# A hybrid decoder layer on eight cores: banks of the recurrent units, four tokens, padded rows

## The edit

T0 goes from 1088 to 1084. Even cores then have 1212 columns (halves A 604, B 608), odd ones 1095 (A 583, B 512) and NP 1081. In the recurrent units the banks of the second z product are lent until its copy into U is done; its last tap is then computed from U in SBUF, by a new function that ScalarE calls between the third and the fourth tanh of the unit before. The conditioning blocks move from ahead of the gate products to behind the first two of them (with one block: behind the second). Rows of y and of the stored residual x1s are padded to 16 columns of 4 bytes, and half B begins at such a boundary.

```diff
-T0 = 1088
+T0 = 1084
+NROW = (NMAX + 15) // 16 * 16
...
-        self.nb = 512 if role else n // 2
+        self.nb = 512 if role else (n // 2 + 15) // 16 * 16
         self.na = n - self.nb
-        sb = self.sb = (self.na + 1) // 2 * 2
+        nh = max(self.na, self.nb)
+        sb = self.sb = (nh + 1) // 2 * 2
+        row_b = self.row_b = (self.na + 15) // 16 * 16
...
# TensorE, z(u):
-            self.lend(b, 3, (c.c0, (u, j)))
+            if j:
+                self.lend(b, 3, (c.lu, (u, 1, "s" if ph == "M" else "p")))
+            else:
+                self.lend(b, 3, (c.c0, (u, 0)))
...
# TensorE, gates(u, blocks):
                 ins.then_inc(c.gate.sem, c.gate.count((u, gi, j)))
                 self.lend(b, 3, (c.tg, (u, gi, j)))
+                if gi and j >= 2 - blocks:
+                    self.ada_step()
...
# TensorE, lru:
             if u + 1 < g.nu:
-                self.ada_step(g.ada_n[u])
-                self.gates(u + 1)
+                self.gates(u + 1, g.ada_n[u])
...
# ScalarE, unit_evict(u):
-            if u > 1:
-                self.wait_ge(c.tuu, u - 2)
-            self.act(c.c0, (u, j), xc[:, j, 0:n], c.ps(b, n), AF.Identity, scale=..., bias=...)
+            if j == 0:
+                if u > 1:
+                    self.wait_ge(c.tuu, u - 2)
+                self.act(c.c0, (u, 0), xc[:, 0, 0:n], c.ps(b, n), AF.Identity, scale=..., bias=...)
+
+    def unit_tap(self, u):
...
+        self.wait_ge(c.lu, (u, 1, "p"))
+        ins = self.e.activation(out=xc[:, 1, 0:npr], in_=U[:, 1, 3:3 + npr], **tap)
+        if ph == "M":
+            self.wait_ge(c.lu, (u, 1, "s"))
+            us = U[:, 1, 3 + npr:3 + npr + 176].rearrange("p (s t) -> p s t", s=SEQS)
+            ins = self.e.activation(out=xc[:, 1, npr:n].rearrange(...), in_=us[:, :, 3:11], **tap)
+        ins.then_inc(c.c0.sem, c.c0.count((u, 1)))
...
# ScalarE, unit_gates(u, tap), after each tanh:
+                if tap is not None and gi == 0 and j == 0:
+                    self.unit_tap(tap)
...
# ScalarE, lru:
-                self.unit_gates(u + 1)
+                self.unit_gates(u + 1, u + 2 if u + 2 < g.nu else None)
...
# SyncE, stores and loads of the residual and of y:
-            self.store(("x1", hf, k), hw.x1_d[k, :, c0:c0 + n], o[:, k, 0:n])
+            self.store(("x1", hf, k), hw.x1_d[k, :, r0:r0 + n], o[:, k, 0:n])
-            self.load("x1b%d" % k, x1b[:, k, 0:g.nb], hw.x1_d[k, :, g.na:g.n])
-        y0 = g.na - g.halo
+            self.load("x1b%d" % k, x1b[:, k, 0:g.nb], hw.x1_d[k, :, g.row_b:g.row_b + g.nb])
+        y0 = g.row_b
```

More of the change, by code:

```diff
@@ L62, in __init__ @@
         snb = self.snb = up64(2 * n) // 2
-        self.nb = 512 if role else n // 2
+        self.nb = 512 if role else (n // 2 + 15) // 16 * 16
         self.na = n - self.nb
-        sb = self.sb = (self.na + 1) // 2 * 2
-        sbb = self.sbb = up64(2 * self.na) // 2
+        nh = max(self.na, self.nb)
+        sb = self.sb = (nh + 1) // 2 * 2
+        sbb = self.sbb = up64(2 * nh) // 2
+        row_b = self.row_b = (self.na + 15) // 16 * 16
+        assert row_b + self.nb <= NROW
         spf = self.spf = (NP + 1) // 2 * 2
@@ L120, in __init__ @@
         self.halves = {
-            "A": dict(c0=0, n=self.na, npr=self.na, halo=self.halo, y0=0),
-            "B": dict(c0=self.na, n=self.nb, npr=npr - self.na, halo=0, y0=self.na - self.halo),
+            "A": dict(c0=0, n=self.na, npr=self.na, halo=self.halo, row=0),
+            "B": dict(c0=self.na, n=self.nb, npr=npr - self.na, halo=0, row=row_b),
         }
@@ L181, in __init__ @@
         self.w_fdn = di("w_ffn_down", [3, 8, 128, 16, 256])
-        self.y = do("y", [16, 128, NMAX])
+        self.y = do("y", [16, 128, NROW])
         self.o_pool_p = do("o_pool_p", [128, 8, 15])
@@ L190, in __init__ @@
         self.o_fconv_s = do("o_fconv_s", [128, 96, SEQS, 2])
-        self.x1_d = nc.dram_tensor("x1s", [16, 128, NMAX], F32, kind="Internal").ap()
+        self.x1_d = nc.dram_tensor("x1s", [16, 128, NROW], F32, kind="Internal").ap()
         sb = lambda n, s, dt: st.enter_context(nc.sbuf_tensor("sb_" + n, s, dt))
@@ L204, in __init__ @@
         self.fix = sb("fix", [128, 2, 16], F32)
-        self.rstd = sb("rstd", [128, NMAX], F32)
+        self.rstd = sb("rstd", [128, NROW], F32)
         self.stl = sb("stl", [128, 16, SEQS, 3], F32)
@@ L524, in z, with gates @@
                 ins.then_inc(c.z.sem, c.z.count((u, j)))
-            self.lend(b, 3, (c.c0, (u, j)))
+            if j:
+                self.lend(b, 3, (c.lu, (u, 1, "s" if ph == "M" else "p")))
+            else:
+                self.lend(b, 3, (c.c0, (u, 0)))
         c.freed["z", u] = (c.z, (u, 1))
-    def gates(self, u):
+    def gates(self, u, blocks=0):
         c, g = self.c, self.g
@@ L974, in unit_evict, with unit_gates @@
                          c.ps(b, NSAMP, npr).rearrange("p (s t) -> p s t", s=SEQS), AF.Copy)
-            if u > 1:
-                self.wait_ge(c.tuu, u - 2)
-            self.act(c.c0, (u, j), xc[:, j, 0:n], c.ps(b, n), AF.Identity, scale=c.cv(CV_WLC + 48 + ch + j),
-                     bias=c.cv(CV_BLC + ch + j))
-    def unit_gates(self, u):
+            if j == 0:
+                if u > 1:
+                    self.wait_ge(c.tuu, u - 2)
+                self.act(c.c0, (u, 0), xc[:, 0, 0:n], c.ps(b, n), AF.Identity, scale=c.cv(CV_WLC + 48 + ch),
+                         bias=c.cv(CV_BLC + ch))
+    def unit_tap(self, u):
+        c, g = self.c, self.g
+        ph, blk, n, npr = g.unit(u)
+        s, ch = u % 2, 2 * blk + 1
+        U = c.f32v(g.o_u, 2, g.su)
+        xc = c.f32v(g.o_xc + s * 2 * 4 * g.sn, 2, g.sn)
+        tap = dict(func=AF.Identity, scale=c.cv(CV_WLC + 48 + ch), bias=c.cv(CV_BLC + ch))
+        if u > 1:
+            self.wait_ge(c.tuu, u - 2)
+        self.wait_ge(c.lu, (u, 1, "p"))
[3 more added lines that the diff above has]
+            us = U[:, 1, 3 + npr:3 + npr + 176].rearrange("p (s t) -> p s t", s=SEQS)
+            ins = self.e.activation(out=xc[:, 1, npr:n].rearrange("p (s t) -> p s t", s=SEQS), in_=us[:, :, 3:11], **tap)
+        ins.then_inc(c.c0.sem, c.c0.count((u, 1)))
+    def unit_gates(self, u, tap=None):
         c, g, hw = self.c, self.g, self.hw
@@ L1035, in lru @@
         self.unit_evict(0)
+        self.unit_tap(0)
         self.front_end(0)
         self.unit_evict(1)
+        self.unit_tap(1)
         self.unit_gates(0)
@@ L2186, in norm @@
         h = g.halves[hf]
-        n, c0 = h["n"], h["c0"]
+        n, c0, r0 = h["n"], h["c0"], h["row"]
         o = c.f32v(g.o_oa if hf == "A" else g.o_ob, 16, g.sb)
@@ L2397 @@
         n = OWNS[hf]
+        g = Geo(hf)
+        yy = np.concatenate([yy[0:g.na - g.halo], yy[g.row_b:g.row_b + g.nb]], axis=0)
         y_p[b, hf * T0:hf * T0 + n] = yy[0:n]
```

## The computation

```python
h = rmsnorm(x, g_pre1) * (1.0 + scale1) + shift1        # scale, shift from silu(c) @ w_ada
z = h @ w_in                                            # 2048 -> 1024 + 2048 + 2048 + 2048
u_pool, u_lru, g_pool, g_lru = jnp.split(z, ...)
xc = u_lru conv (width 4, depthwise, causal) + b        # 3 earlier tokens of each channel
r = sigmoid(xc @ w_rg + b_rg)                           # 8 diagonal blocks of 256 x 256
i = sigmoid(xc @ w_ig + b_ig)
a = exp(-8 * r * softplus(-lam))
h_t = a_t * h_{t-1} + sqrt(1 - a_t^2) * i_t * xc_t      # scan over the tokens
merged = sigmoid(g_pool) * (y_pool @ w_pool_up) + sigmoid(g_lru) * (y_lru @ w_lru_up)
x = x + gate1 * rmsnorm(merged @ w_out, g_post1)
up = h2 @ w_ffn_up                                      # 2048 -> 12288, conv of width 3
x = x + gate2 * rmsnorm((gelu(gate) * value) @ w_ffn_down, g_post2)
```

## Baseline

| | |
|---|---|
| measured time | 2251.12 us, median of 3 (2248.98 to 2251.74) |
| profiled execution | 2252.0 us; span of its slowest core (core 4) 2250.4 us |
| even cores 0, 2, 4, 6 | 2247.5, 2248.6, 2250.4, 2248.4 us |
| odd cores 1, 3, 5, 7 | 2237.8, 2234.1, 2240.1, 2239.9 us |
| core 4: TensorE, VectorE, ScalarE busy | 2085.2 (93%), 972.9 (43%), 769.2 us (34%) |
| core 4, 300 to 400 us: TensorE, VectorE, ScalarE | 96.67, 79.38, 68.73 us |
| core 4, 200 to 300 us: the same | 93.18, 94.80, 91.05 us |
| core 5, 400 to 500 us: the same | 93.16, 96.86, 94.49 us |
| core 4, TensorE idle before gate products, whole span | 12.7 us, of it 10.9 released by ScalarE |
| core 5, the same | 20.8 us, of it 19.3 released by ScalarE |
| core 4, chain that ended last | TensorE L386 85%, DMA of w_ada 6%, issue 3%, VectorE 2%, ScalarE 2% |

### Profiler output for the unedited kernel

One profiled execution on the slowest core, in us unless ns is written; L12 is line 12 of the kernel. 1 busy time (PEld: TensorE's weight loads), 2 busy tenths in 40 slices (PEclk: granted clock), 3 DMA queues, 4 the chain that ended last, 5 costly groups with the idle time before them and its releaser, 6 DMA issues.

```text
span 2250.4 us, 37777 instructions; the slowest of 8 cores (2234.1 to 2250.4 us)
## 1 busy us (share of the span) xinstructions
PE 2085.2 (93%) x14906; PEld 1129.6 (50%) x15200; DVE 972.9 (43%) x1998; ACT 769.2 (34%) x1091; POOL 138.1 (6%) x265
## 2 busy tenths in 40 slices
PE   1359999999999999999999999999999999999995
PEld 0234445455555555555555555555555555555554
DVE  0527997511111112165776664200057766561004
ACT  2328995310000001355455544201144444441001
POOL 0000100000000000000000000000000000000000
PEclk8569999999999999999999999999999999999998
DMA  9987997355565656888998777877677999769973
GB/s 231 189 140 122 145 151 137 74 98 100 113 110 96 110 97 137 177 218 155 183 194 137 124 133 129 171 131 132 123 138 157 168 168 157 136 126 203 181 127 104
DMA packets 60983, 321.89 MB, mean 143 GB/s; under 512 B 7040, under 2 KB 11648, under 8 KB 28800
## 3 DMA queue, kind: packets, MB, share of 16 engines
q0 software_dynamic: 37584, 262.68, 68.4%
q1 hardware_dynamic: 23216, 56.69, 7.6%
HBM read 558.82 MB, written 23.20 MB: 259 GB/s over the span
## 4 chain that ended last, share of the span: by engine, by line
PE 86%; DMA 7%; issue 3%; DVE 2%; ACT 2%; SPq 0%; DVEq 0%; POOL 0%; ACTq 0%; POOLq 0%
PE ps_all L386 85%; DMA sb_w<-w_ada 6%; ACT sb_R L836 1%; DVE sb_R L1377 1%; DMA sb_R<-xm 1%; DVE sb_R L1380 1%; DMA sb_w<-w_in 0%; PE ps_all L444 0%; PE ps_all L419 0%; DVE sb_R L1617 0%; SPq L2261 0%; ACT sb_R L1205 0%; ACT sb_stl L836 0%; DVEq L342 0%; DVE sb_wsm L1377 0%
## 5 line engine op out<-in xcount | busy, mean ns | idle before, releaser
L386 PE MATMUL ps_all<-sb_R,sb_w 128*128 128x512 bf16 (+3 forms) x13796 | 1983.7, 303 | 25.1 <-DVE sb_R L1377 4.0
L386 PEld LDWEIGHTS ps_all<-sb_R,sb_w 128*128 128x128 bf16 x14080 | 1080.6, 98 | 924.2 <-issue 29.3
L836 ACT ACTIVATE sb_R<-ps_all 128x480 f32<-128x480 f32 (+5 forms) x364 | 196.3, 573 | 684.3 <-PE ps_all L386 658.9
L1380 DVE SCALAR_TENSOR_TENSOR sb_R<-sb_R,sb_cvec 128x128 f32<-128x128 f32 (+3 forms) x528 | 330.3, 673 | 30.6 <-ACT sb_R L836 22.9
L1377 DVE TENSOR_TENSOR sb_R<-sb_R 128x608 f32<-128x608 f32 (+7 forms) x163 | 165.7, 1024 | 147.6 <-ACT sb_R L836 136.5
L836 ACT ACTIVATE sb_R<-sb_R 128x608 f32<-128x608 f32 (+5 forms) x184 | 166.8, 927 | 57.2 <-DMA sb_R<-xm 45.1
L836 ACT ACTIVATE sb_R<-ps_all,sb_cvec 128x608 f32<-128x608 f32 (+2 forms) x168 | 155.3, 926 | 20.5 <-PE ps_all L386 16.2
L836 ACT ACTIVATE sb_stl<-ps_all 128x608 f32<-128x608 f32 (+1 forms) x58 | 39.1, 675 | 354.4 <-PE ps_all L386 354.4
L1377 DVE TENSOR_TENSOR sb_wsm<-sb_wsm,sb_stl 128x608 f32<-128x608 f32 x55 | 43.3, 788 | 226.6 <-ACT sb_stl L836 226.6
L1377 DVE TENSOR_TENSOR sb_R<-sb_R,sb_rstd 128x608 f32<-128x608 f32 (+2 forms) x120 | 107.2, 910 | 29.5 <-ACT sb_rstd L836 28.5
L1380 DVE SCALAR_TENSOR_TENSOR sb_rstd<-sb_rstd,ps_all 128x1216 f32<-128x1216 f32 x8 | 11.4, 1422 | 249.2 <-PE ps_all L386 249.2
(11 more groups left out here) (65 smaller groups left out, 549.3 us busy)
## 6 DMA issues: line engine op xcount, KB each, us to landing
sb_w<-w_ffn_up POOLq DMA_DIRECT2D x96, 1024.0 KB, 10.5
sb_w<-w_ada POOLq DMA_DIRECT2D x48, 1024.0 KB, 16.1
sb_w<-w_ffn_down POOLq DMA_DIRECT2D x48, 1024.0 KB, 9.9
sb_w<-w_in POOLq DMA_DIRECT2D x28, 1024.0 KB, 10.7
sb_w<-w_out POOLq DMA_DIRECT2D x16, 1024.0 KB, 10.3
sb_R<-xm SPq DMA_DIRECT2D x4, 2432.0 KB, 39.9
sb_R<-xm SPq DMA_DIRECT2D x32, 304.0 KB, 11.3
x1s<-sb_R SPq DMA_DIRECT2D x32, 304.0 KB, 10.6
```

The source lines that it names most:

```text
L386: ins = self.e.matmul(self.c.ps(b, c1 - c0, c0 - groups[0][0]), lhsT=lhsT, rhs=rhs[:, c0:c1], start=first, stop=last)
L836: self.e.activation(out=out, in_=in_, func=func, **kw).then_inc(signal.sem, signal.count(key))
L1380: self.e.scalar_tensor_tensor(out=out, in0=in0, scalar=scalar, in1=in1, op0=op0, op1=op1).then_inc(signal.sem, signal.count(key))
```

## On the chip

Run time stayed within half a per cent, down by 0.25%.

| | before | after |
|---|---|---|
| measured time, median | 2251.66 us (18 runs) | 2246.69 us (18 runs) |
| even cores, median span | 2249.4 us | 2242.8 us |
| odd cores, median span | 2238.6 us | 2235.4 us |

The ratio is 0.9975, with a 95% interval of [0.9967, 0.9983]: 0.25% faster, about 5.6 us. Some executions of either kernel are disturbed on one half of the chip and take up to several hundred us longer; the ratio and all spans leave them out, the medians of the first row do not. The spans of before are the medians over 17 executions beside the experiments, those of after over the 12 of this comparison; in these two sets of runs the kernel before differed by somewhat under 1 us.

A forecast was written before the change was run, and what follows sets the result against it. Both core kinds were taken as bound by TensorE almost everywhere. Even: 2250.4 - 6.4 - 1.4 = 2242.6; odd: 2240.1 + 5.9 - 2.5 = 2243.5, slowest; measured times lie about 1 us over the span: 2244.8 us, range 2240 to 2250.

The forecast's parts named there:

- A column costs 0.41 ns a step, four of them 6.4 us on an even core: z products: 0.41 ns a column from two widths; four columns less over 3920 steps save an even core 6.4 us.
- The odd cores rise by 5.9 us: Odd cores gain four columns in those steps, lose them in 320 steps of prompt units: 5.9 us more.
- The even core wins 0.2 us in each of 7 units: Recurrent units, even core: earlier banks could return 0.6 us, VectorE's work leaves 0.2 a unit, 1.4 us over 7.
- The odd core wins 2.5 us over 15 units: Recurrent units, odd core: 0.2 to 0.3 us less between a prompt unit's z products, main units fill VectorE; 2.5 us.
- The odd cores become the slowest, at 2243.5 us: Program end: odd cores at 2240.1 + 5.9 - 2.5 = 2243.5 us, even ones at 2242.6 us.
- The late tap as the way to slower: Moved tap reaches VectorE late: half of 1.25 us in each of the odd core's 16 units, 2257 us; slower 0.05.
- The tap costs ScalarE 1.25 us as before: Recurrent units: the moved tap keeps its 1.25 us on ScalarE and lands just before VectorE wants it.
- The padded rows: nothing waits for them: Padded rows: nothing waits for them, so the sum has no term for them.

The follow-up runs named there:

- the variant with the longest period: The changed kernel with the second product's last tap read from PSUM again, banks held by it, blocks still between gate products: ratio 0.9976 to the kernel before.

## Afterwards

### Why the prediction came out near the time, and where its steps failed

The main cause of the measured outcome is the four columns that the even cores gave up. An even core sets the end before and after. With T0 = 1084 and everything in the recurrent units as before (only the rows of y and x1s padded), the kernel ran at 0.9975 of the old time, exactly what the whole change gives; with T0 = 1088 and the new order of the units it ran at 1.0007. The forecast was 2244.8 us; the median is 2246.69. That it came so near is partly luck: the forecast was added up from the odd cores, 2243.5 us, which in fact ended at 2235.4, and it holds because the even cores, which set the time, had been put only 0.9 us below.

- **A column costs 0.41 ns a step, four of them 6.4 us on an even core: right.** With the columns alone the even cores fell from 2249.4 to 2243.2 us, by 6.2; with the new order in both kernels the same columns were worth 7.8 (2250.6 to 2242.8), and the intervals are about 3 us wide to either side. The price came from z products of 1216 and of 1091 columns, and it held in the halves as well, where a step of half A is 512 and 92 columns wide: on core 4 of the changed kernel a matmul of 92 columns takes 204 ns in the mean and one of 96 takes 206. The z products of core 4 went from 16.61 to 16.56 us for 32 steps of four columns less, 1.6 ns a step. The Trainium skill, "TensorE: Matmul & The Clock Gate", section "Back-to-back issue gap", gives N / 2.4 + 2.5 ns for a lone matmul of N columns at the full clock, by which four columns are 1.7 ns, an estimate; by that rule the trace agrees.
- **The odd cores rise by 5.9 us: too much.** The columns alone raised them by 3.4 us in the old order (2238.6 to 2242.0) and by 4.2 in the new one (2231.2 to 2235.4). Behind the recurrent units the count holds: from the first product behind the last gate products to the end, the mean of the four odd cores of a profiled execution went from 1706.6 to 1713.4 us in the old order and from 1708.1 to 1712.9 in the new one, 6.7 and 4.7 us more. Ahead of it they were 3.2 and 1.2 us quicker, where the sum had let four columns more in the main units cancel four less in the prompt units. Those stretches are not bound by TensorE's columns alone, and what the 1.2 to 3.2 us consist of stays open.
- **The even core wins 0.2 us in each of 7 units: it won almost nothing.** With 1084 tokens, five units took 117.0 us in the old order and 116.8 in the new one; of the five, four became 0.2 us longer (23.16 to 23.33 us) and one 0.9 shorter (24.39 to 23.50). The step that failed is the place of the blocks, which the sum put at nothing. With early banks but the conditioning blocks left ahead of the gate products, five units took 115.2 us: the early banks, with the tap that moves for them, gain 0.4 us a unit, more than the 0.2 forecast, and the place of the blocks takes 0.3 back. Between the products they stand ahead of gate products that ScalarE already waits for, 0.40 us twice a unit, and the next tanh and VectorE behind it wait too.
- **The odd core wins 2.5 us over 15 units: mis-sized, it was 7.4.** With the new order alone the odd cores went from 2238.6 to 2231.2 us. The gap between z products of a prompt unit was forecast to go from 6.1 to 5.8 us; it went from 6.19 to 5.62, since the third tanh starts 4.31 us after the z products (263.17 to 267.48) where 4.6 was counted. With the old number of tokens a prompt unit took 21.00 us in the old order and 20.34 in the new one, about 5 us in eight units. The sum also left out the waits for conditioning weights: 5.3 us a core before (mean of the four odd cores of the profiled execution), 3.1 with the new order alone, 2.7 after the whole change. The two make up about 7 of the 7.4 us. In the main units nothing was won, as forecast: 21.1 us before, 21.2 after.
- **The odd cores become the slowest, at 2243.5 us: wrong.** They ended 7 us ahead of the even ones. The time followed the even cores, whose slowest went from 2250.6 to 2244.6 us (median of the slowest even span of each execution), by 6.0 where 7.8 was forecast; most of the missing 1.8 us are the 1.4 of the units. The time lies 1.5 us over the span, where the text of the sum says about 1 and its numbers use 1.3. The slowest even span and this distance make 2246.1 us, 1.3 over the forecast; the median of all 18 runs lies another 0.6 higher.
- **The late tap as the way to slower: it did not come.** On core 5 the tap of 1.28 us runs behind the third tanh (268.54 to 269.82); VectorE begins the first tile of that unit at 269.51, and the tap of the second has ended before VectorE reaches it.
- **The tap costs ScalarE 1.25 us as before: wrong in the main units.** There it is now two instructions, 1.28 us for the prompt and 0.48 for the sample tokens, where one of 1.37 was. On core 4 the next instruction begins 1.57 us after the tap's start (301.29 to 302.86) and began 1.24 us after it before (297.06 to 298.30), 0.3 us more in each main unit. Whether this cost time was not tried by itself.
- **The padded rows: nothing waits for them. Not shown.** With T0 = 1088, where they move addresses on the odd cores only, the kernel is as fast as before, but those cores do not set the time. At T0 = 1084 every run has them, so what they give or cost the even cores is not separated from the columns; that the count for the columns alone gave 6.4 us and 6.2 were measured speaks against a large part.

With 1084 tokens the new order is worth 6.6 us to the odd cores, and neither half of it gives much alone. With the blocks ahead and early banks, odd cores end at 2241.6 us; with the blocks behind and banks held by the tap, at 2242.5; with neither at 2242.0; with both at 2235.4. A block behind a gate product fills TensorE's wait only if the bank of the next product is free when the block ends; with the bank held by the tap, that product waits another 1.00 us, and a prompt unit takes 21.3 us in place of 20.3. The Trainium skill, "PSUM — Partial Sum Buffer", section "PSUM bank collisions raise a hardware error", says why the wait cannot be dropped: TensorE may not write a bank that ScalarE is reading. No run here shows what would follow.

### What to carry to other kernels

When cores share the work unevenly, price a column from two widths of the same product and move tokens until both kinds of core end together; here the count was 6.4 us on the cores that set the end, and 6.2 and 7.8 were measured in two pairs of kernels. A change of order that helps only the core that ends early is worth nothing by itself: all four variants with 1084 tokens ran at 0.9971 to 0.9976, while their odd cores ended anywhere from 2235 to 2242.5 us. Filler work between dependent products helps where the matrix engine limits the stage and hurts where the engine that reads the products does: the same two blocks, moved between the products, took 0.4 us off a prompt unit of the odd core and put 0.3 us on a unit of the even core.

### What the runs showed that was not expected

- Moving the conditioning blocks, 0.6 us each, behind gate products halved the wait for their weights on the odd cores (5.3 to 2.7 us a core, 0.0 in the variant with the longest period): DMA ran at a share of 0.99 from 250 to 330 us on core 5 before and of 0.97 after, so the loads have no slack there, and a block that runs 1 us later finds its weights landed more often. That this is the whole cause was not tried by itself.
- VectorE was near its limit before, but not at it. It and ScalarE were busy for 89.52 and 86.03 of 93 us in the even core's units (232 to 325 us of core 4), and with T0 = 1084 in the old order for 89.91 and 86.49. With early banks and the blocks ahead of the gate products they reached 90.06 and 88.15, and four of five units took 22.9 us each in place of 23.2. The windows of core 4, of the kernel before and of that one:

```profile
232.00:325.00 93.00, 87.29 (x529) 44.10 (x539) 89.52 (x116) 86.03 (x72) 8.19 (x16) 1.00 0.90 146
...
232.00:325.00 93.00, 88.96 (x550) 44.88 (x548) 90.06 (x116) 88.15 (x78) 8.00 (x16) 1.00 0.91 150
```

The columns are window, length, busy TensorE, its weight loads, VectorE, ScalarE, GpSimd, granted clock, DMA share and GB/s. The only wait that the timeline of the second kernel's core 4 lists for VectorE from 210 to 275 us is 0.17 us a unit, between two of its own instructions; in the changed kernel it also waits 0.30 to 0.33 us a unit for a tanh.
